# Retention in chunks of 128 with two f32 states in turn, and the outputs of a step behind the first half of the next K projection

**Trace summary.** How to read it: one execution, slowest core, us unless ns; L and a number is a source line. 1 busy time by engine, 2 the same in 40 slices (tenths; PEclk the granted TensorE clock), 3 DMA queues, 4 the chain that set the end, 5 groups by cost and what they waited for, 6 DMA issues and landing times.

```text
span 1245.3 us, 21910 instructions; the slowest of 8 cores (1239.7 to 1245.3 us)
## 1 busy us (share of the span) xinstructions
PE 1160.8 (93%) x7017; PEld 598.5 (48%) x7140; DVE 584.2 (47%) x1058; ACT 461.0 (37%) x1010; POOL 333.4 (27%) x424
## 2 busy tenths in 40 slices
PE   3889999999999999999999989979889889999997
PEld 2445444545554545554454545545545445454443
DVE  3764445442222455556122365565566565321276
ACT  3442233322222444443222245445455445322143
POOL 2332222221000111011333434334334334333300
PEclk9999999999999999999999999989989989999999
DMA  9634111112455986873611125724734733911074
GB/s 232 181 86 68 35 34 35 34 35 46 95 102 102 158 142 110 134 127 62 134 34 35 35 86 158 180 90 169 171 105 153 169 120 101 262 35 34 2 229 194
DMA packets 38000, 134.34 MB, mean 108 GB/s; under 512 B 4736, under 2 KB 8960, under 8 KB 33024
## 3 DMA queue, kind: packets, MB, share of 16 engines
q0 software_dynamic: 10080, 56.63, 27.3%
q1 hardware_dynamic: 27808, 76.30, 18.7%
HBM read 160.56 MB, written 28.98 MB: 152 GB/s over the span
## 4 chain that ended last, share of the span: by engine, by line
PE 74%; DVE 8%; DMA 6%; ACT 5%; issue 5%; POOL 1%; SPq 1%; DVEq 0%; ACTq 0%; POOLq 0%
PE psf L416 73%; DVE tf L1107 3%; DMA nrp<-arF 2%; DMA arF<-c_cos 2%; PE psh L419 1%; DMA w<-wb 1%; ACT ob L1238 1%; DMA pms<-c_maskX 1%; ACT th L944 1%; ACT arH L1304 1%; ACT mgd L476 1%; DVE th L953 1%; DMA mgd<-xp 0%; ACT arH L1200 0%; DVE arH L1335 0%
## 5 line engine op out<-in xcount | busy, mean ns | idle before, releaser
L416 PE MATMUL psf<-hT,w 128*128 128x512 bf16 (+1 forms) x3367 | 673.0, 350 | 10.5 <-DMA w<-wb 3.9
L416 PEld LDWEIGHTS psf<-hT,w 128*128 128x128 bf16 x3456 | 312.5, 98 | 331.1 <-issue 15.3
L416 PE MATMUL psf<-ob,w 128*128 128x512 bf16 (+1 forms) x958 | 195.8, 347 | 0.1
L556 ACT ACTIVATE tf<-psf,hbg 128x512 f32<-128x512 f32 (+1 forms) x95 | 60.2, 633 | 203.8 <-PE psf L416 199.7
L416 PEld LDWEIGHTS psf<-ob,w 128*128 128x128 bf16 x960 | 86.8, 98 | 90.6
L567 DVE SCALAR_TENSOR_TENSOR tf<-tf,psf 128x512 f32<-128x512 f32 (+1 forms) x79 | 47.9, 606 | 172.4 <-PE psf L416 164.2
L416 PE MATMUL psf<-w,hT 128*128 128x512 bf16 (+1 forms) x595 | 126.8, 362 | 1.8 <-ACT th L944 1.1
L571 POOL TENSOR_TENSOR mgd<-tf,mgd 128x512 bf16<-128x512 f32 (+1 forms) x79 | 78.8, 1006 | 156.1 <-DVE tf L567 156.1
L1107 DVE TENSOR_TENSOR tf<-psf,arF 128x512 f32<-128x512 f32 (+1 forms) x160 | 95.6, 609 | 34.9 <-POOL arH L1110 12.9
L416 PEld LDWEIGHTS psf<-w,hT 128*128 128x128 bf16 x608 | 58.4, 98 | 58.4 <-issue 1.5
L1110 POOL TENSOR_TENSOR th<-tf 128x512 bf16<-128x512 f32 x32 | 40.7, 1272 | 154.8 <-DVE tf L1107 101.0
(11 more groups left out here) (180 smaller groups left out, 1180.4 us busy)
## 6 DMA issues: line engine op xcount, KB each, us to landing
w<-wb POOLq DMA_DIRECT2D x38, 1024.0 KB, 9.1
mgd<-xp SPq DMA_DIRECT2D x16, 512.0 KB, 10.5
arH<-cmk POOLq DMA_DIRECT2D x12, 512.0 KB, 14.4
arH<-cmv POOLq DMA_DIRECT2D x10, 512.0 KB, 10.7
gaux<-sret SPq DMA_DIRECT2D x8, 512.0 KB, 4.6
xbuf<-sret SPq DMA_DIRECT2D x8, 512.0 KB, 5.3
stgt<-sret SPq DMA_DIRECT2D x8, 512.0 KB, 4.9
hbt<-sret SPq DMA_DIRECT2D x8, 512.0 KB, 5.8
```

What stands on the lines that cost most here:

```text
L416: P.op('pe', lambda e: e.matmul(out, lhsT=lhsT, rhs=rhs, start=start, stop=stop), reads=reads, writes=[wbuf])
L556: P.op('act', lambda e, fg=fg, ti=ti, n=n, bcol=bcol: e.activation(out=tf[ti][:, 0:n], in_=psf[fg][:, 0:n], func=AF.Tanh, bias=hbg[:, bcol ...
```

**Old kernel.**

| | before |
|---|---|
| time, median of 2 runs | 1248.02 us (1247.66 to 1248.39) |
| the profiled execution: its time, its span | 1246.86 us, 1245.3 us |
| PE busy | 1160.8 us (93%) |
| VectorE, ScalarE, GpSimd busy | 584.2 us, 461.0 us, 333.4 us |
| granted TensorE clock over the span (1 is full) | 0.988 |

**Reference program.**

```python
def retention(q, k, v, state0):
    # o_n = sum_{m<=n} gamma_h^(n-m) (q_n . k_m) v_m, computed chunkwise (exact per token)
    ...
    def step(S, blk):
        qc, kc, vc = blk
        s = jnp.einsum('bihd,bjhd->bhij', qc, kc) * inner[None]
        o = (jnp.einsum('bhij,bjhe->bihe', s, vc)
             + jnp.einsum('bihd,bhde->bihe', qc, S) * q_dec[None, :, :, None])
        S = (S * chunk_dec[None, :, None, None]
             + jnp.einsum('bjhd,bjhe->bhde', kc * k_dec[None, :, :, None], vc))
        return S, o
    ...

def mixer_layer(...):
    h = rms_norm(x, norm_g)
    z = h @ w_in  # (B, L, IN_TOTAL)
    ...
    # branch A: multi-scale retention (4 heads, 256 wide)
    q = rotary(rq.reshape(B, L, RET_HEADS, RET_DK), pos)
    k = rotary(rk.reshape(B, L, RET_HEADS, RET_DK), pos) * (RET_DK ** -0.5)
    v = rv.reshape(B, L, RET_HEADS, RET_DV).astype(jnp.float32)
    o, new_ret = retention(q, k, v, ret_state.astype(jnp.float32))
    o = o * lax.rsqrt(jnp.mean(o * o, axis=-1, keepdims=True) + EPS) * ret_norm_g.astype(jnp.float32)
    o = o.reshape(B, L, RET_WIDTH).astype(x.dtype) * jax.nn.silu(rg)
    y_ret = o @ w_ret_o
    ...
    # branches B (gated convolution) and M (cross-attention), then the gated merge
    merged = g_ret * y_ret + g_conv * y_conv + g_mem * y_mem
    y = x + merged @ w_out
    return y, new_ret.astype(x.dtype), new_conv
```

**Modification.** The retention chunk is 128 tokens instead of 256: the four score blocks of a step are 128x128 each and lie in one bank, one VectorE instruction masks all four, and there are four state updates and four casts in a step instead of two and two. The f32 state alternates between two places, and the bf16 states have four places instead of two. The outputs of a step (`outs_of`) move behind the first half of the next K projection, and the transposes of finished outputs (`tail`) and the samples' `s_out` behind the first half of the Q projection. One of the two transpose banks becomes a seventh bank for results. The work on the samples at a new head is regrouped: the four projected halves of q and k in one bank, v and the gate in matmuls of 512 columns, the masked copies of k (`kdm`) on ScalarE, and `samp_b` ahead of the state updates. Mask and decay tables have a semaphore each, the final state is sent right behind its update, and the first items of the last projection are reordered.

```diff
-RC2 = 256
+RC2 = 128
...
-        _v, BL_S32 = arF.view(0, 512); S32 = _v
+        S32 = []; B_S32 = []
+        for o_ in (0, 3072):
+            _v, _b = arF.view(o_, 512); S32.append(_v); B_S32.append(_b)
...
+        B_mk = Buf('maskXr'); B_qd = Buf('qdecXr'); BL_csS = [Buf('csS')]
...
+        B_gsg1 = [Buf('gsg') for _ in range(4)]
         _v, BL_Sqb = arH.view(0, 2048); Sqf = _v; Sqb = _v.rearrange("p (j c e) -> p j c e", j=4, c=2)
-        Sbf = []; B_Sbf = []; stmX = []; B_stmX = []
-        for i in range(2):
+        Sbf = []; B_Sbf = []
+        for i in range(4):
             _v, _b = arH.view(2048 + i * 512, 512); Sbf.append(_v.rearrange("p (c e) -> p c e", c=2)); B_Sbf.append(_b)
-            _v, _b = arH.view(3072 + i * 768, 768); stmX.append(_v); B_stmX.append(_b)
+        stm1, B_stm1 = arH.view(4096, 512)
...
+        assert len(free_h) == 2
+        psf.append(psh[1][:].bitcast(F32)); B_psf.append(B_psh[1])
+        free_h[:] = [0]
+        free_f.append(6)
...
         def tables(h):
-            P.op('sp', lambda e: e.dma_start(out=maskX, in_=c_maskX[h]), writes=[B_mq], dma_sem='hc')
-            P.op('sp', lambda e: e.dma_start(out=qdecX, in_=c_qdecX[h].partition_broadcast(128)), writes=[B_mq], dma_sem='hc')
+            more = [B_qx] if h == 0 else []
+            P.op('sp', lambda e: e.dma_start(out=qdecX, in_=c_qdecX[h].partition_broadcast(128)), writes=[B_qd] + more, dma_sem='hcq')
+            P.op('sp', lambda e: e.dma_start(out=maskX, in_=c_maskX[h]), writes=[B_mk] + more, dma_sem='hcm')
...
+        def proj_rot(h, off, rs, n, cs, Bcs, lo, hi_, Bdst, mid=None):
             WA, BWA, WB, BWB = ret_w(h)
             fps = [falloc(), falloc()]
             for dch in range(2):
                 for k in range(8):
                     mm(psf[fps[dch]][:, 0:n], WA[:, k, off + dch * 128:off + (dch + 1) * 128], hT[:, k, rs],
                        k == 0, k == 7, [B_hT, BWA], B_psf[fps[dch]])
+                if dch == 0 and mid is not None:
+                    mid()
...
+            fq = falloc()
+            for z in range(4):
+                off = (z // 2) * 256 + (z % 2) * 128
+                for k in range(8):
+                    mm(psf[fq][:, z * 128:z * 128 + 128], WA[:, k, off:off + 128], hT[:, k, LP:NT], k == 0, k == 7, [B_hT, BWA], B_psf[fq])
+            pv_ = psf[fq][:, 0:512].rearrange("p (a d t) -> p a d t", a=2, d=2)
+            qkv = qkS.rearrange("p (a d t) -> p a d t", a=2, d=2)
+            cb = [csS[:, z * 128:z * 128 + 128].unsqueeze(1).to_broadcast([128, 2, 128]) for z in range(2)]
...
+            P.op('pool', lambda e: e.tensor_tensor(out=qkv[:, :, 1, :], in0=tv[2], in1=tv[3], op=ALU.add),
+                 reads=[B_tf[ts[2]], B_tf[ts[3]]], writes=[BL_qS, BL_kS])
...
-            P.op('dve', lambda e: e.tensor_tensor(
-                out=kdm, in0=psh[hi][:, 0:256].unsqueeze(1).to_broadcast([128, 4, 256]),
-                in1=rmd[:, h * 4:(h + 1) * 4].unsqueeze(2).to_broadcast([128, 4, 256]), op=ALU.mult),
-                reads=[B_psh[hi]] + BL_rmd, writes=BL_kdm)
+            for r in range(4):
+                P.op('act', lambda e, r=r: e.activation(out=kdm[:, r, :], in_=psh[hi][:, 0:256], func=AF.Copy, scale=rmd[:, h * 4 + r:h * 4 + r + 1]),
+                     reads=[B_psh[hi]] + BL_rmd, writes=BL_kdm)
             hfree(hi)
...
+        def rms_sq(views, bufs, n, outs, Bo):
+            st = stat()
+            rs_ = ssb[:, st * 4:st * 4 + n]
             for c in range(n):
...
+                P.op('act', lambda e, c=c: e.activation(out=outs[c], in_=views[c], func=AF.Square, scale=1.0 / 16, accum_out=ssb[:, st * 4 + c:st * 4 + c + 1]),
+                     reads=[bufs[c]], writes=[Bo[c], B_st[st]])
+
+            def rest():
+                P.op('pool', lambda e: e.tensor_scalar(out=rs_, in0=rs_, scalar1=EPS, scalar2=None, op0=ALU.add), reads=[B_st[st]], writes=[B_st[st]])
+                P.op('pool', lambda e: e.tensor_tensor(out=rs_, in0=rs_, in1=mhalf[:, 0:n], op=ALU.pow), reads=[B_st[st]] + RC, writes=[B_st[st]])
+            return rs_, B_st[st], rest
...
+            P.op('act', lambda e: e.activation(out=gsg1[:, c, :], in_=psf[f][:, 256:512], func=AF.Silu), reads=[B_psf[f]],
+                 writes=[B_gsg1[c]] + (B_x[0] if first else []))
             ffree(f)
 
...
+            P.op('act', lambda e: e.activation(
+                out=kdt1.rearrange("p c e -> p (c e)"), in_=psh[hi][:], func=AF.Copy, scale=kdecX[:, h:h + 1]),
+                reads=[B_psh[hi]] + BL_kdecX, writes=BL_kdt)
+            hfree(hi)
+
+        def r_scores(ki, qi):
+            fs = falloc()
             for c in range(4):
...
+                    o_ = dch * 512 + c * 128
+                    mm(psf[fs][:, c * 128:(c + 1) * 128], th_[ki][:, o_:o_ + 128], th_[qi][:, o_:o_ + 128], dch == 0, dch == 1,
+                       [B_th[ki], B_th[qi]], B_psf[fs])
+            P.op('dve', lambda e: e.tensor_tensor(
+                out=stm1.rearrange("p (c t) -> p c t", c=4), in0=psf[fs][:, 0:512].rearrange("p (c t) -> p c t", c=4),
+                in1=maskX.unsqueeze(1).to_broadcast([128, 4, RC2]), op=ALU.mult),
+                reads=[B_psf[fs], B_mk], writes=B_stm1)
+            ffree(fs)
 
         def kv_state(h, n):
-            cc = n % 2
+            c = n % 4
             fkv = falloc()
             for dch in range(2):
-                for jb in range(2):
-                    c = cc * 2 + jb
-                    mm(psf[fkv][:, dch * 256:dch * 256 + 256], kdt1[:, c, dch * 128:(dch + 1) * 128], vtm1[:, c, :],
-                       jb == 0, jb == 1, [BL_kdt, B_vtm1], B_psf[fkv])
+                mm(psf[fkv][:, dch * 256:dch * 256 + 256], kdt1[:, c, dch * 128:(dch + 1) * 128], vtm1[:, c, :],
+                   True, True, [BL_kdt, B_vtm1[c]], B_psf[fkv])
+            S, BS = S32[n % 2], B_S32[n % 2]
+            So, BSo = S32[(n + 1) % 2], B_S32[(n + 1) % 2]
             if n > 0:
-                P.op('dve', lambda e: e.scalar_tensor_tensor(out=S32, in0=S32, scalar=CDX[h], in1=psf[fkv][:], op0=ALU.mult, op1=ALU.add),
-                     reads=[B_psf[fkv], BL_S32], writes=[BL_S32])
+                P.op('dve', lambda e: e.scalar_tensor_tensor(out=S, in0=So, scalar=CDX[h], in1=psf[fkv][:, 0:512], op0=ALU.mult, op1=ALU.add),
+                     reads=[B_psf[fkv], BSo], writes=BS)
             else:
-                P.op('dve', lambda e: e.tensor_copy(out=S32, in_=psf[fkv][:]), reads=[B_psf[fkv]], writes=[BL_S32])
+                P.op('dve', lambda e: e.tensor_copy(out=S, in_=psf[fkv][:, 0:512]), reads=[B_psf[fkv]], writes=BS)
             ffree(fkv)
 
         def kv_cast(h, n):
-            if n < 7:
-                P.op('act', lambda e: e.copy(out=Sbf[(n + 1) % 2].rearrange("p c e -> p (c e)"), in_=S32),
-                     reads=[BL_S32], writes=[B_Sbf[(n + 1) % 2]])
+            S, BS = S32[n % 2], B_S32[n % 2]
+            if n < 15:
+                P.op('act', lambda e: e.copy(out=Sbf[(n + 1) % 4].rearrange("p c e -> p (c e)"), in_=S),
+                     reads=BS, writes=[B_Sbf[(n + 1) % 4]])
             else:
-                P.op('sp', lambda e: e.dma_start(out=nrp[h].rearrange("(c p) e -> p c e", p=128), in_=S32.rearrange("p (c e) -> p c e", c=2)),
-                     reads=[BL_S32], dma_sem='o_nrp', is_out=True)
-
...
+                P.op('sp', lambda e: e.dma_start(out=nrp[h].rearrange("(c p) e -> p c e", p=128), in_=S.rearrange("p (c e) -> p c e", c=2)),
+                     reads=BS, dma_sem='o_nrp', is_out=True)
+
+        def o_pair(h, g, qdi, pr2):
             f = falloc()
             for cb in range(2):
-                c = cc * 2 + cb
+                c = pr2 * 2 + cb
+                n = g * 4 + c
                 oview = psf[f][:, cb * 256:cb * 256 + 256]
...
+                mm(oview, stm1[:, c * 128:(c + 1) * 128], vtm1[:, c, :], True, n == 0, [B_stm1, B_vtm1[c]], B_psf[f])
                 if n > 0:
                     for dch in range(2):
...
+                        mm(oview, th_[qdi][:, dch * 512 + c * 128:dch * 512 + c * 128 + 128], Sbf[c][:, dch, :], False, dch == 1,
+                           [B_th[qdi], B_Sbf[c]], B_psf[f])
             return f
...
         load_cs(0)
         tables(0)
         P.tag = 'ret'
         qi = prot(0, 0)
+        qdi = tha()
+        qdec(qi, qdi)
+        s_cast(0, 0, 0)
+        s_cast(0, 0, 1)
         samp_a(0)
         pull(projM, 99)
         load_cs(1)
         projR = None
-        fins = []
+        pend = {'rest': [], 'fin': []}
+
+        def outs_of(i, qd):
+            h, g = i // 4, i % 4
+            P.tag = 'ret'
+            fo = [o_pair(h, g, qd, 0), o_pair(h, g, qd, 1)]
+            for (rest, fin) in [o_norm(fo)] + ([samp_c(h)] if g == 3 else []):
+                pend['rest'].append(rest)
+                pend['fin'].append(fin)
+            if g < 3:
+                kv_cast(h, 4 * g + 3)
+            P.tag = 'ret'
+
+        def flush(k):
+            for fn in pend[k]:
```

(144 more changed lines are left out.)

70 lines of the change are left out of this document (17 added, 53 removed).

**Predicted.** TensorE was taken to bound the retention loop, through its waits, streamed columns and clock. Gains of 15 (bank waits), 14 (new heads), 10 (clock) and 8 (columns) less 3 for new waits made 44 us: 1204 us, range 1191 to 1220.

**Effect.** The edit saved 1.1% of the run time.

The changed kernel takes 1234.18 us (median of 8 runs) against 1247.76 us on the same chip before: a ratio of 0.9892 (0.9872 to 0.9911), 13.6 us less. Foretold were 1204 us, 44 us less, so less than a third of the gain came and the time lies outside the range.

What follows compares the result with a forecast made beforehand.

Steps and rivals of the forecast that it cites:

- The waits of the outputs on a bank: In each of 16 steps, outputs wait about 1 us for a bank VectorE holds with Q's rotation; 15.0 us nearly vanish.
- The columns: Per step, two score-value matmuls of 256 columns dropped and four score matmuls halved: 0.5 us a step, 8 us in all.
- The old stall at a new head: At three later heads PE waits 13.6 us as VectorE stands behind the final state's DMA; a second place removes it.
- The clock: After the wait at a new head the granted clock falls, losing 3.4 us; about 10 us for three heads regained.
- New waits: 3 us kept against the gain, for a tighter chain of state updates and only one transpose bank left.
- The feared chain of state updates: Four chained updates and casts delay Q's rotation; PE waits 4 us per step, 64 us in all, ending at 1265 us.

**Why the prediction was wrong.**

**Outcome.** The change made the kernel 13.6 us faster (1234.18 against 1247.76 us, ratio 0.9892), not 44. The main cause: in two steps around each of three new heads the old stall was replaced by a new one of the same size (156.0 us for the six steps after, 156.1 before). Of the nine loads that matter there, asked for beside two weight blocks, eight landed after 12 to 21 us instead of 4 to 6, and the change had put instructions that need them ahead of the outputs' normalisation on ScalarE and GpSimd. With only the two weight requests moved to a later step, the same code took 42.0 to 42.7 us for such a pair instead of some 52, and on the core with the fewest waits these loads landed after 3.5 to 5.8 us at the second new head, and it ended at 1202.4 us. The step of the prediction that failed is its term for new waits: it kept 3 us, and PE on the profiled core waited some 24 us.

**The waits of the outputs on a bank (15 us): right, bar 3 us.** In each step the outputs had waited about 1 us for a bank that VectorE held with the rotation, and this was foretold to nearly vanish. After the change PE's waits on the rotation were 2.7 us in all on four of the eight cores, 3.4 and 4.1 us on two, and 9.6 and 17.8 us on the last two, where a single one took up to 6.8 and 7.7 us: there VectorE stood before a late sine table.

**The columns (8 us): not measured apart, and with the waits a little high.** Fewer and narrower matmuls were to save 0.5 us a step. An undisturbed step went from 19.98 to 18.73 us, 1.25 us less; the prediction's two terms come to 0.94 us of waits and 0.5 us of columns, 1.44 us. The first step's interval gained 3.2 us, some 2 us more than such a step, which no term had.

**The old stall at a new head (14 us): the wait named is gone, the conclusion failed.** The prediction named VectorE standing behind the DMA of the final state, and that wait is gone: on no core does VectorE wait for that DMA after the change. But the kernel before, with nothing changed but the two weight requests at each of three heads moved to a later step, lost those waits too, and ran in 1228.01 us against 1246.65 us. In it SyncE, which issues in order, had asked for the score mask beside the two weight blocks, and since the next load was counted to the same buffer as the mask, its request waited until the mask had landed: it went out 12.3 us later (873.04 to 885.34 us). The store of the state went out at 896.18 us, 6.1 us before VectorE got its place. Without the weights beside it the mask held the next request 2.0 us, and the store went out 9.6 us before the place was wanted. The prediction treated the single place as the whole cause and did not ask why the DMAs were late just there.

**The clock (10 us): too large, and mostly not given back.** The prediction booked 3.4 us a head for the low clock behind the wait, taken from the granted clock alone, though PE was idle for part of that time. In the kernel before, the two steps around the second new head took 51.95 us, and 45.13 us with only the weight requests moved. Of the 6.8 us PE's wait was 4.45 us, so by this estimate the clock cost 2.4 us. After the change PE idled 8.56 us there, and the granted clock was 0.91, 0.50 and 0.74 in the three 4 us stretches from 884 to 896 us, between the upper level of 2.4 GHz and the lower of 1.2 GHz: 3.4 us of clock missing, as before. But the pair took 52.00 us against 42.05 us on the core with the fewest waits when only the weight requests were moved, and 8.56 of these 9.95 us are the wait, so some 1.4 us are left for the clock. About 1 us of the 3.4 booked came back at this head. On that core, where PE never waited over 1.1 us in the loop, the clock was 0.998 over the whole kernel. By the Trainium skill, TensorE: Matmul & The Clock Gate, What's actually happening, the array has just these two clocks and the lower is the state it returns to when idle; the trace agrees, with 0.50 as its lowest stretch.

**New waits (3 us): the term that broke the sum.** The prediction gave its reason for 3 us as a tighter chain of state updates and a single transpose bank; loads it did not look at. Measured on the profiled core were three waits for the samples' normalised outputs, 16.8 us, and one of 6.85 us behind the rotation's sine table. The first three came through two orders that the diff shows. First, the casts of a quarter's states moved from behind the Q projection of their own step to the end of the step before, ahead of the squares of the outputs. A load asked for at 845.2 us was cast at 874.4 us before the change, 29 us later; at the same place after it, ScalarE stood ready for one 8 us after it was asked for (861.7 and 869.7 us), and it came at 876.0 us. The load now comes ahead of work that PE waits for. Second, the scaling of Q by its table moved ahead of the reciprocal root on GpSimd. Both queues stood at once: the casts' second load came at 881.7 us and the table at 882.1 us, for outputs that PE had finished at 873.7 us. Hence moving the casts alone gave nothing (1237.53 us), though the squares then started on time, at 875.0 us. A third order added 2.7 us: the samples' own root stood behind K's rotation on GpSimd, which ran from 886.4 to 889.1 us.

**And under both, the burst.** With the casts and the scaling of Q both moved back the time was still 1227.6 us, since VectorE then stood before the samples' mask. Each placement of the two weight blocks or of the waiting instructions met some load of the loop: states, decay table, mask, or the rotation's tables. The changed kernel and five variants of it took 1224 to 1238 us; the sixth, with the weights asked for behind the first half of K's projection, had cores at 1217 to 1232.5 us where the granted clock was 0.989 or more, and none faster. In two of the six variants the least held cores end at 1202 and 1208 us. On those cores most of the missing 30 us was thus a loss to late loads; that it can all be had on every core at once is not shown. By the Trainium skill, DMA: Bandwidth & Descriptors, Issuing engines are not separate DMA queues, DMAs of different issuing engines run on the same 16 DMA engines and interleave. The traces agree: the weights are asked for by GpSimd, the states by SyncE, and at the second new head the states' 4 to 6 us became 14 and 19.

**The feared chain of state updates** did not bite. It was the prediction's way to a slower kernel: four chained updates and casts in a step delay Q's rotation. With the weights asked for later, the core with the fewest waits had none over 1.1 us in the whole loop, and 5.3 us in all.

**Left open.** Why the same program's cores meet the burst differently (1202 to 1230 us in one execution) is not settled. In that execution the 1202.4 us core asked for its states at least 0.9 us ahead of the weights in two of the three bursts, and the 1230 us core asked for the first of them 0.1 to 0.6 us behind in all three, which fits, but no run fixed that order alone. A second cause on record was not tested either. In every kernel here the rotation's two tables share a buffer, so SyncE asks for the sine table only when the cosine table has landed, 11.3 us later at the second new head of the changed kernel (874.60 and 885.93 us), and whatever it has to ask for next stands behind that. A buffer for each was not tried, nor keeping the tables in place for all heads, nor fetching one weight block at a time.

**What to carry to other kernels.**

When work moves earlier on an in-order engine, list the loads that it waits for and what then stands behind it: an instruction with a late load ahead of the critical chain can cost the whole delay, and nothing where it stood before. When a wait ends on a DMA, look up the queue of requests from it, for one that went out long after the one ahead of it: here 12.3 us behind a mask table of 128 KB, beside two 1 MB weight blocks. Asking for those at another time took the kernel before from 1246.65 to 1228.01 us, about the gain of the whole rewrite of the loop. There the next load was counted to the mask's buffer and had to wait until the mask had landed: give each load a buffer and a semaphore of its own. Take a stall into the sum with its clock only once it is clear that no other stall will follow it at the same place.

**What the runs showed of the hardware.**

A 64 KB table landed 19.2 us after it was asked for, as late as a block of 512 KB beside it (19.4 us): small loads asked for in the burst were no quicker than large ones. A stall of twice the length cost no more clock: some 2.4 us behind a wait of 4.45 us before the change and 1.4 us behind one of 8.56 us after it, both by comparison with the same steps without the stall, though in both 3.4 us of granted clock were missing. And the cores of one execution differed by 28 us with one program and equal work, 1202.4 us at a granted clock of 0.998 and 1230.1 us at 0.990; why is open.
